# Moving TensorE's overflow branch from behind the first to ahead of the last expert block

**Trace summary.** The page is one execution under the profiler, slowest core; times in us unless marked ns, Lnnn a source line. Parts: engine busy times, 40 slices in busy tenths (PEclk is TensorE's granted clock), DMA queues, the critical chain, the costliest instruction groups (busy, mean ns, idle before and its releaser), DMA issues.

```text
span 1757.8 us, 17707 instructions
## 1 busy us (share of the span) xinstructions
PE 1632.2 (93%) x6680; PEld 708.5 (40%) x6680; DVE 654.7 (37%) x1385; ACT 377.0 (21%) x921; POOL 71.3 (4%) x91
## 2 busy tenths in 40 slices
PE   5999998988999997999799999998889999979996
PEld 2445454462333332333244455444453333323332
DVE  1685665351222321323377122224541322322331
ACT  2124344231001010101320234333320101001000
POOL 1100000100000000000000000001100000000000
PEclk8999999989999998999899999998999999989998
DMA  9981723259999999999967022023299999999996
GB/s 356 372 310 36 285 96 150 94 221 380 429 427 389 427 428 426 426 428 412 353 198 260 22 71 74 1 96 148 104 370 424 426 426 426 427 428 427 425 428 278
DMA packets 106314, 523.01 MB, mean 298 GB/s; under 512 B 7862, under 2 KB 46119, under 8 KB 81646
## 3 DMA queue, kind: packets, MB, share of 16 engines
q1 hardware_dynamic: 81120, 485.11, 68.0%
q10 hardware_dynamic: 17118, 17.46, 3.1%
q0 software_dynamic: 7984, 19.20, 3.0%
HBM read 520.83 MB, written 6.37 MB: 300 GB/s over the span
## 4 chain that ended last, share of the span: by engine, by line
PE 79%; DMA 11%; DVE 4%; SPq 2%; issue 1%; ACT 1%; ACTq 0%; DVEq 0%
PE psum L2236 19%; PE psum L2267 10%; PE psum L2282 10%; PE psum L1993 10%; PE psum L1803 8%; PE psum L1965 4%; DMA ring<-in_moe_w_down_dram 3%; PE psum L1858 3%; DMA ring<-in_moe_w_up_dram 2%; PE psum L2214 1%; DMA HT<-in_moe_w_up_dram 1%; DMA ring<-in_ada_w_dram 1%; DMA XN<-in_moe_w_up_dram 1%; SPq L482 1%; PE psum L1832 1%
## 5 line engine op out<-in xcount | busy, mean ns | idle before, releaser
L2236 PE MATMUL psum<-ring,V 128*32 128x512 f32 (+2 forms) x1408 | 337.0, 615 | 23.8 <-DMA HT<-in_moe_w_up_dram 10.4
L2282 PE MATMUL psum<-V,W 128*128 128x512 f32 x448 | 219.1, 615 | 3.2 <-DVE X L1597 1.1
L1597 DVE TENSOR_TENSOR X<-X,psum 128x512 f32<-128x512 f32 x224 | 153.7, 687 | 109.6 <-PE psum L2282 109.6
L2267 PE MATMUL psum<-ring,V 128*64 128x512 f32 (+2 forms) x704 | 190.1, 607 | 3.3 <-DMA ring<-in_moe_w_down_dram 3.3
L2236 PEld LDWEIGHTS psum<-ring,V 128*32 128x32 f32 (+2 forms) x1408 | 111.6, 132 | 193.5 <-issue 193.5
L1140 DVE SCALAR_TENSOR_TENSOR W<-ring,cact,W 128x512 f32<-128x512 f32 (+1 forms) x224 | 138.5, 618 | 7.7
L1025 ACT ACTIVATE V<-psum,modall,scls 128x128 f32<-128x128 f32 x216 | 81.2, 456 | 279.9 <-PE psum L2214 261.7
L2236 PE MATMUL psum<-HT,V 128*32 128x512 f32 (+2 forms) x256 | 119.9, 623 | 14.4 <-DMA XN<-in_moe_w_up_dram 8.9
L2282 PEld LDWEIGHTS psum<-V,W 128*128 128x128 f32 x448 | 72.8, 189 | 149.8 <-DVE X L1597 85.3
L2236 PE MATMUL psum<-XN,V 128*32 128x512 f32 (+2 forms) x272 | 127.5, 624 | 0.6 <-issue 0.2
L1034 ACT ACTIVATE V<-psum 128x512 f32<-128x512 f32 x28 | 16.7, 597 | 500.8 <-PE psum L2245 399.4
(11 more groups left out here) (333 smaller groups left out, 1807.0 us busy)
## 6 DMA issues: line engine op xcount, KB each, us to landing
ring<-in_moe_w_gate_dram SPq DMA_DIRECT2D x44, 2048.0 KB, 23.4
ring<-in_moe_w_up_dram SPq DMA_DIRECT2D x44, 2048.0 KB, 18.3
ring<-in_moe_w_down_dram SPq DMA_DIRECT2D x44, 2048.0 KB, 23.3
ring<-in_ada_w_dram SPq DMA_DIRECT2D x16, 2048.0 KB, 15.4
HT<-in_moe_w_gate_dram SPq DMA_DIRECT2D x10, 2048.0 KB, 20.2
XN<-in_moe_w_up_dram SPq DMA_DIRECT2D x9, 2048.0 KB, 21.2
XN<-in_moe_w_gate_dram SPq DMA_DIRECT2D x8, 2048.0 KB, 26.7
ring<-in_ada_w_dram ACTq DMA_DIRECT2D x16, 1024.0 KB, 5.2
```

What stands on the lines that cost most here:

```text
L1597: return dve.tensor_tensor(x3[:, c, cols], x3[:, c, cols], sum_bank(p, hf, c), ALU.add)
L2236: ins = pe.matmul(bank[2 + 2 * i + b][half * w:(half + 1) * w, :], V[:, col:col + w], slot3(x)[:, k, :], start=(k == 0), stop=(k == KC - 1))
L2267: ins = pe.matmul(bank[6 + hf][half * w:(half + 1) * w, :], HIDDEN_T[:, col:col + w], slot3(x, 4)[:, k, hf * HALF:(hf + 1) * HALF], start= ...
L2282: pe.matmul(sum_bank(p, hf, c), PICK[p % 2][:, c * P:(c + 1) * P], Y[:, hf * HALF:(hf + 1) * HALF], start=True, stop=True).then_inc(s["sum ...
```

**Timings so far.**

| what | value |
|---|---|
| time, median of 3 | 1759.61 us (1756.81 to 1759.77) |
| the profiled execution | 1759.61 us, span 1757.8 us |
| TensorE matmul busy | 1632.2 us, 93% of the span |
| DMA moved | 523.01 MB, mean 298 GB/s |
| chain that ended last | PE 79%, DMA 11%, DVE 4% |

**Reference program.**

```python
def hier_moe(h, w_group, b_group, w_expert, b_expert, w_gate, w_up, w_down):
    ...
    xs = h[row_tok].reshape(n_blocks, MOE_BLOCK, h.shape[1])
    def expert_block(args):
        xb, e = args
        return (jax.nn.silu(xb @ w_gate[e]) * (xb @ w_up[e])) @ w_down[e]
    ys = lax.map(expert_block, (xs, block_e)).reshape(rows, h.shape[1])
    return jnp.zeros_like(h).at[row_tok].add(ys * row_w[:, None].astype(h.dtype))
```

**Change tried.** Blocks 1 to 12 leave the branch and stand once, straight behind `down(0)`. Only the last block stays in both sides, as `last_block`. The load of the flag and the branch now come behind `token_sums(12)`. TensorE's explicit wait for the flag ahead of the load is gone. The order of the matmuls is the same.

```diff
--- before.py
+++ after.py
@@ -2289,17 +2289,18 @@
                 hidden_t(0)
                 rows(1, 1)
                 down(0)
-
-                def further_blocks():
-
-                    gate_up(1)
-                    token_sums(0)
-                    for p in range(1, NB - 2):
+                gate_up(1)
+                token_sums(0)
+                for p in range(1, NB):
+                    if p < NB - 2:
                         gate_up(p + 1, between=p)
                         down(p)
                         token_sums(p)
-                    down(NB - 2)
-                    token_sums(NB - 2)
+                    elif p == NB - 2:
+                        down(p)
+                        token_sums(p)
+
+                def last_block():
 
                     p, n = NB - 1, halves(NB - 1)
                     w = P // n
@@ -2324,10 +2325,9 @@
                             if part == 2:
                                 ins.then_inc(s["dn_pe"].sem, 1)
 
-                pe.wait_ge(*s["flag_ready"](1))
                 most = pe.value_load(flag[0:1, 0:1], min_val=0, max_val=S)
                 with pe.If(most > 0):
-                    further_blocks()
+                    last_block()
                     pe.wait_ge(*s["y_evac"](2 * NB))
                     ohs = W[:, 0:4 * TC * E].rearrange("p (a n) -> p a n", n=2 * E)
                     for bb in range(OV_ROUNDS):
```

**Outcome.** The kernel now needs 0.88% more time.

The changed kernel takes 1774.74 us (median of 4 runs, 1774.13 to 1775.42) against 1759.69 us before: a ratio of 1.0088, 95% interval 1.0074 to 1.0101. It is 15 us slower, more than twice the 6.5 us that were forecast and above the range. Of the four runs before, three lie between 1756.81 and 1759.77 us; the fourth took 8937.83 us, for a reason not known, and stays out of the ratio. The profiled execution took 1773.69 us, with a span of 1771.9 us, 14.1 us longer than the span before. Bytes, packets and matmuls are the same in both profiles.

The account below looks back on a forecast made before the run. The weight stream bounds the old place, TensorE's slot releases the new one. About 4 us in layer 0 plus 3 us in layer 1, less about 0.5 us: 1759.6 + 6.5, or 1766 us, range 1758.5 to 1770 us.

Parts of the forecast that it names:

- The old place is nearly free: Behind down(0), the weight stream sets the pace, so an earlier block 1 gains only 0 to 1 us a layer.
- The cause of the price, the jump: TensorE's idle of 4.97 and 4.24 us is fetching the taken branch's code; 4 to 5 us expected wherever the branch stands.
- The place, ahead of the loads' release: Ahead of the last block's gate and up matmuls, the chain runs on TensorE, whose slot releases let the last down weights issue.
- The size, the step that failed: The branch at its new place adds about 4 us in layer 0 and 3 us in layer 1.
- The loads already queued: When the last down weights are issued the stream runs dry, DMA share 0.81 and 0.86; little queued work hides a delay.
- The forecast's rival: Sequencer hides the fetch at the new place and the old place's 4.97 and 4.24 us reach the end: about 1751 us; faster 0.1.

**Why the prediction was right in direction and too small in size.**

The main cause: the branch jumps to a side that does not stand next in TensorE's code, which takes about 6 us here (records of 6.42 and 5.96 us), and it now does so just ahead of the matmuls that release the slots for the last weights of each layer. TensorE stands idle for 6.60 and 5.88 us, the matmuls behind the pause run slowly for another 1.34 and 2.17 us, and the weight stream meanwhile runs out of loads: the DMA share over those matmuls is 0.13 and 0.36, where it was 0.93 and 0.97. With the branch taken out the kernel took 1760.04 us, against 1774.74 us with it at the new place and 1759.69 us with it at the old one.

- **The old place is nearly free: right.** The forecast put 0 to 1 us a layer on leaving it. Without any branch the kernel is 1.001 times as long as before (0.9997 to 1.0023), so the 4.97 and 4.24 us of idle there were worth nothing that can be measured. The trace of the changed kernel shows where they went: into waits for block 2's up weights.
- **The cause of the price, the jump: borne out.** The forecast read the idle as fetching the taken branch's code. With the sides exchanged, so that the side that runs stands next, the same decision took 89 and 85 ns and the kernel 1760.28 us; loading the flag without branching left 1758.80 us. That the jump's time is a fetch was not tested by itself, but in all eight of TensorE's jumps in the traces it ends 1.3 to 1.6 us behind a packet of the instruction queue. This fits the Trainium skill, "Runtime: NRT & Kernel Launch", section "Instruction fetch mechanics", which says that a taken branch out of the code at hand has to wait until that code is fetched. The Trainium skill, "Advanced Engine Details and Errata", section "Control Flow Timing", gives about 108 ns for a compare-and-branch; the branch that goes straight on came near that here (85 and 89 ns), while TensorE's jumps took 3.43 to 6.67 us.
- **The place, ahead of the loads' release: right.** With the branch moved one step on, behind the last block's gate and up matmuls, the kernel took 1761.51 us, and most of the idle of 4.36 and 4.75 us passed while weights came in.
- **The size, the step that failed: the price at the new place, put at 4 us for layer 0 and 3 us for layer 1, where 8.0 and 6.1 us were measured.** In the chain of waits the run of layer 1's value projections (L1965) begins at 891.83 us instead of 883.86, 7.97 us later; the other 6.1 us of the 14.1 came behind it. Three terms make the difference.
  - The forecast took the idle at the old place, 4 to 5 us, for the price. It was the price less the work that covered it: the branch's record was 6.42 and 5.87 us, and 1.7 us of layer 0's ran under matmuls already handed over. At the new place the token sums ahead of the branch left 0.3 us of cover, so 6.60 and 5.88 us stayed as idle. A likely reason is that from the third on each of them waits in the program for one of VectorE's sums: the last block's token sums have no such wait, and with the sides exchanged the jump behind them began 7.2 us before their matmuls ended.
  - The slow matmuls behind the pause were left out, put at nothing without a reason, though the first matmul behind the branch at its old place already showed 1.03 us in layer 0. After the idle the granted clock was 0.84 and 0.77 over the gate matmuls instead of 1.00, the first of them at half speed, 1.2 GHz, as their 1.07 us against 0.59 to 0.62 us show. The 64 gate matmuls took 8.39 and 9.22 us instead of 7.05: 1.34 and 2.17 us.
  - The loads already queued were expected to hide about 1 us of the delay in each layer. In layer 0 they hid nothing: a start 6.25 us later (the gate matmuls begin at 829.40, not 823.15) plus 1.34 us make 7.59 us, and the layer ends 7.97 us later. In layer 1 the last down transfer was issued 16.56 us later, of which 7.97 came from layer 0, and landed at 1756.02 instead of 1741.95, 14.07 us later; with little queued ahead of it, it took 15.82 us instead of 18.31, so about 2.5 us came back.

The forecast's rival, that TensorE's sequencer runs far enough ahead to hide the jump and the idle saved at the old place reaches the end, at 1751 us, failed on both halves: 6.60 and 5.88 us of idle stood at the new place, and a kernel without the branch is no faster than the one before.

**What to carry to other kernels.**

Before moving a branch, read its own record, not the idle behind it: the idle is about the price less whatever work was already handed over, and that cover differs from place to place. If TensorE's record is long, let the side that nearly always runs stand next behind the test, where the branch took under 0.1 us here, and let the jump over the rare side fall where the engine waits anyway. Where a transfer stream is the limit, a pause of the engine that frees its buffers is paid once the loads queued ahead have run out (in full in layer 0 here, all but about 2.5 us in layer 1), and the slow matmuls after the pause are paid as well.

**What had not been expected of the hardware.**

- In layer 0 the price did not change with the length of code jumped over: 6.42 us both before, over blocks 1 to 13 and the overflow code, and after, over the last block and the overflow code alone. Yet jumps differ: TensorE's range from 3.43 us, with the DMA engines idle, to 6.67 us under weight transfers, and ScalarE and SyncE went on within 0.2 us of theirs in layer 0.
- A pause of 6.60 us, and one of 5.88 us, brought the clock down to its lower level by the time the gate matmuls began, and these ran 1.34 and 2.17 us longer, a fifth to over a third of the pause on top of it.
